# Head groups of the first stream as asides, and half of its early value sums on VectorE

## The edit

The first stream's head groups from the third on (`INLINE` = 2) are asides: `aside_to` runs their parts between VectorE's steps, in windows of their own (`FIRST_WINDOWS`), and their exponentials are asides of ScalarE. The first two groups run in line, in the windows (0, 0) and (0, 8). The score products of two heads are placed together and at earlier steps, the window of tile 1's top-16 lies two steps later, and the second pass's work begins at step 36 instead of 40. Value gathers are issued one by one from step 8, alternately with the next `u` gather, where before eight of them were issued together at step 8. Of the first 40 value rows, those of even picks from 8 on (16 rows) are summed on VectorE instead of TensorE.

```diff
+SECOND = 36
+FIRST_WINDOWS = ((0, 0), (0, 8), (12, 23), (23, 34), (34, 44))
+INLINE = 2
...
 def topk_window(p, i):
...
-    return step_base(p) + FIRST, step_base(p) + FIRST + WIDE
+    return step_base(p) + FIRST_WINDOWS[-1][1] + 2, step_base(p) + FIRST + WIDE + 2
...
+def queries_of(p, h):
+
+    if p:
+        return queries_before(h)
+    return () if h % 2 else tuple(range(2 * h + (2 if h == 2 else 0), 2 * h + 4))
...
-        score = {("sc", h): (0, 0, 5, 11, 15, 19, 24, 29)[h] for h in range(PH)}
+        score = {("sc", h): (0, 0, 5, 5, 12, 12, 18, 18)[h] for h in range(PH)}
...
-    begin, end = step_base(p - 1) + (FIRST if p == 1 else LAG + 2), step_base(p)
+    begin, end = step_base(p - 1) + (SECOND if p == 1 else LAG + 2), step_base(p)
...
-                span(b, b + head, step_base(p) + head + LAG + MERGE_LATE)
+                span(b, b + head, step_base(p) + head + LAG + MERGE_LATE, lambda m: p or m < LAG or m % 2)
...
         def head_window(p, k):
 
-            ends = [AHEAD[p, "sc", h + n - 1] for h, n in head_groups(p)] + [FIRST if p == 0 else step_base(p) + CARRY if carries(p) else step_base(p) - OVER]
+            if p == 0:
+                return FIRST_WINDOWS[k]
+            ends = [AHEAD[p, "sc", h + n - 1] for h, n in head_groups(p)] + [step_base(p) + CARRY if carries(p) else step_base(p) - OVER]
             return ends[k], ends[k + 1]
...
             for m in range(STEPS_IN_ALL):
-                if m == NU:
+                if m == LAG:
                     pool.wait_ge(job_done, JOB[0, "xo", 1] + 1)
-                    for v in range(NV):
-                        gather_values(v)
...
-                if m >= LAG + NV:
+                if m >= LAG:
                     gather_values(m - LAG)
...
+            asides += [(first + (after - first) * 6 // SEGS + 1, group_exps, (0, k)) for k, (first, after) in enumerate(FIRST_WINDOWS) if k]
...
+            asides[:0] = [(0, -k) for k in range(INLINE, len(FIRST_WINDOWS))]
+
+            def aside_steps(p, i, k):
+
+                if i > 0:
+                    return topk_steps(p, i, k)
+                first, after = FIRST_WINDOWS[-i]
+                return first + round((after - first) * k / SEGS)
...
+            def heads_inline(p, k):
+
+                first, after = head_window(p, k)
+                for at, part in enumerate(top_group(p, k)):
+                    peer_to(first + round((after - first) * (at + 1) / SEGS))
...
+                if p == 1:
+                    await_evac(dve, LAST_SC[0])
...
                     if i and not p:
-                        top_group(0, 0)
+                        heads_inline(0, 0)
...
-                for k in range(0 if p else 1, len(head_groups(p))):
-                    top_group(p, k)
-                weigh_group(p, len(head_groups(p)) - 1)
+                for k in range(0 if p else 1, len(head_groups(p)) if p else INLINE):
+                    heads_inline(p, k)
+                if p:
+                    weigh_group(p, len(head_groups(p)) - 1)
```

More of the change, by code:

```diff
@@ L145, in first_tail @@
     for h in range(2, PH):
-        jobs += [(("pq", c), "act", 1, 1) for c in queries_before(h)] + [(("sc", h), "act", 2, 1)]
+        jobs += [(("pq", c), "act", 1, 1) for c in queries_of(0, h)] + [(("sc", h), "act", 2, 1)]
     return jobs
@@ L1391, in trunk @@
                 for h in range(0 if p else 2, PH):
-                    for c in queries_before(h):
+                    for c in queries_of(p, h):
                         project((p, "pq", c), c, hT)
@@ L1586, in trunk, with evac_gated @@
                 n = ncols(g)
+                def evac_gated(some):
+                    for c in some:
+                        evac((p, "u", c), F2[:, c, 0:n], pf((p, "u", c)), ACT.Gelu_apprx_tanh)
                 if p:
@@ L1591, in trunk @@
                         evac((p, "c", c), F1[:, c, 0:n], pf((p, "c", c)))
-                    for c in range(BLK * a, BLK * a + BLK):
-                        evac((p, "u", c), F2[:, c, 0:n], pf((p, "u", c)), ACT.Gelu_apprx_tanh)
+                    evac_gated(range(BLK * a, BLK * a + BLK))
                 if g:
@@ L1727, in trunk @@
                     for k, (h0, some) in enumerate(head_groups(p)):
-                        if k and h == h0 + some - 1:
+                        if p and k and h == h0 + some - 1:
                             group_exps(p, k - 1)
-                k = len(head_groups(p)) - 1
-                peer_to(head_window(p, k)[1] - 1)
-                group_exps(p, k)
+                if p:
+                    k = len(head_groups(p)) - 1
+                    peer_to(head_window(p, k)[1] - 1)
+                    group_exps(p, k)
             for p in range(2 * DEPTH):
@@ L1848, in aside_to @@
                     if not going:
-                        going.append([0, top_k(p, i)])
+                        going.append([0, top_k(p, i) if i > 0 else top_group(p, -i)])
                     k, work = going[0]
-                    if topk_steps(p, i, k) > n:
+                    if aside_steps(p, i, k) > n:
                         return
@@ L2000, in top_group @@
                 h, n = head_groups(p)[k]
[L2001 to L2006, removed]
                 emptied((p, "sc", h + n - 1))
@@ L2022, in top_group @@
                 each(lists, lambda a: dve.max_index(i16[:, a, 0:8], m16[:, a, 0:8], part[a]))
-                breathe()
+                yield
                 if k and carries(p):
@@ L2049, in top_group @@
                 expert_ids(marks, h, n, idx[:, kept, where], layer_of(p)).then_inc(idx_done, n)
-                breathe()
+                yield
                 if k and not carries(p):
                     weigh_group(p, k - 1)
+                if p == 0 and k == len(FIRST_WINDOWS) - 1:
+                    weigh_group(p, k)
+            def heads_inline(p, k):
+                first, after = head_window(p, k)
+                for at, part in enumerate(top_group(p, k)):
+                    peer_to(first + round((after - first) * (at + 1) / SEGS))
             def trunk(p):
```

## The computation

```python
def _peer(h, w_pq, sub_keys, peer_u, peer_v):
    ...
    q = jnp.einsum('td,de->te', t, w_pq).reshape(T, PEER_HEADS, 2, PEER_HALF)
    s = jnp.einsum('thpk,hpnk->thpn', q, sub_keys.astype(q.dtype)).astype(jnp.float32)
    s1, i1 = lax.top_k(s[:, :, 0], PEER_TOPK)
    s2, i2 = lax.top_k(s[:, :, 1], PEER_TOPK)
    cand = (s1[..., :, None] + s2[..., None, :]).reshape(T, PEER_HEADS, PEER_TOPK * PEER_TOPK)
    ...
    top_s, pos = lax.top_k(cand, PEER_TOPK)
    idx = jnp.take_along_axis(cidx, pos, axis=-1).reshape(T, PEER_HEADS * PEER_TOPK)
    g = jax.nn.softmax(top_s, axis=-1).reshape(T, PEER_HEADS * PEER_TOPK).astype(t.dtype)
    ...
        ue = jnp.take(peer_u, ib, axis=0).astype(tb.dtype)
        a = jax.nn.gelu(jnp.einsum('td,ted->te', tb, ue))
        ve = jnp.take(peer_v, ib, axis=0).astype(tb.dtype)
        return jnp.einsum('te,ted->td', gb * a, ve)
```

## Baseline

| | |
|---|---|
| time, median of three runs | 4108.83 us (4105.68 to 4110.06) |
| the profiled execution, its own time | 4111.88 us |
| its span in the profile | 4110.0 us |
| PE busy | 3273.3 us (80%) |
| VectorE (DVE) busy | 2929.3 us (71%) |
| ScalarE (ACT) busy | 1011.5 us (25%) |
| GpSimd (POOL) busy | 2604.4 us (63%) |
| DMA | 1522.37 MB, mean 370 GB/s |
| gathers | 2 x 1152, 1208.11 MB |

### One profiled run, no edit

One profiled execution on the slowest core, in us unless ns is written; L12 is line 12 of the kernel. 1 busy time (PEld: TensorE's weight loads), 2 busy tenths in 40 slices (PEclk: granted clock), 3 DMA queues, 4 the chain that ended last, 5 costly groups with the idle time before them and its releaser, 6 DMA issues. The chain is left out here.

```text
span 4110.0 us, 37140 instructions
## 1 busy us (share of the span) xinstructions
PE 3273.3 (80%) x11224; PEld 1943.7 (47%) x11224; DVE 2929.3 (71%) x5930; ACT 1011.5 (25%) x2939; POOL 2604.4 (63%) x2318
## 2 busy tenths in 40 slices
PE   9999989898789788875848769897868866756666
PEld 6876646665546235664335426564635422212211
DVE  2110589988667878887776789997868776676754
ACT  1001331122422322122223421121313222321233
POOL 0000476676567677787777776777647777777775
PEclk9999999999889899887878969898879989988876
DMA  5445799999999999999999999999999999999998
GB/s 214 153 144 194 261 344 386 377 397 406 377 391 407 384 402 405 402 404 407 410 404 395 407 373 377 404 403 406 409 403 367 393 409 409 407 411 409 409 410 347
DMA packets 462382, 1522.37 MB, mean 370 GB/s; under 512 B 41220, under 2 KB 45604, under 8 KB 462184
## 3 DMA queue, kind: packets, MB, share of 16 engines
q0 software_dynamic: 331776, 1208.11, 74.9%
q1 hardware_dynamic: 130408, 311.90, 20.2%
HBM read 1512.62 MB, written 7.23 MB: 370 GB/s over the span
## 5 line engine op out<-in xcount | busy, mean ns | idle before, releaser
L989 POOL DMA_INDIRECT urow<-in_peer_u_dram,idx x1152 | 1323.3, 1149 | 1051.4 <-DVE idx L1927 440.8
L989 POOL DMA_INDIRECT vrow<-in_peer_v_dram,idx x1152 | 1278.8, 1110 | 437.5 <-issue 316.3
L1057 PE MATMUL ps<-vrow,diag 128*128 128x512 f32 (+1 forms) x2068 | 987.7, 694 | 393.8 <-DMA vrow<-in_peer_v_dram,idx 344.9
L1084 PE MATMUL ps<-RH,W 128*128 128x256 f32 (+1 forms) x4544 | 1174.5, 420 | 120.2 <-DMA W<-in_w_in_dram 46.2
L1084 PEld LDWEIGHTS ps<-RH,W 128*128 128x128 f32 x4544 | 892.0, 198 | 409.9 <-issue 96.3
L1793 DVE CUSTOM_DVE_ANT_0 urow<-urow,T 128x1024 f32<-128x1024 f32 x712 | 869.5, 1224 | 200.4 <-DMA urow<-in_peer_u_dram,idx 152.3
L1809 DVE SCALAR_TENSOR_TENSOR X<-vrow,wts,X 128x1024 f32<-128x1024 f32 x590 | 759.3, 1287 | 114.9 <-issue 95.8
L1057 PEld LDWEIGHTS ps<-vrow,diag 128*128 128x128 f32 (+1 forms) x2068 | 332.1, 195 | 998.5 <-issue 792.3
L1793 DVE CUSTOM_DVE_ANT_0 urow<-urow,ps 128x1024 f32<-128x1024 f32 x376 | 456.4, 1218 | 282.4 <-DMA urow<-in_peer_u_dram,idx 277.8
L1488 ACT ACTIVATE gel<-dots 128x4 f32<-128x4 f32 x288 | 59.0, 205 | 1782.3 <-DVE dots L1793 1759.0
L1084 PE MATMUL ps<-RB,W 128*128 128x256 f32 (+1 forms) x1024 | 253.4, 408 | 6.8 <-DVE RV L2232 3.1
(11 more groups left out here) (271 smaller groups left out, 2309.0 us busy)
## 6 DMA issues: line engine op xcount, KB each, us to landing
W<-in_w_in_dram SPq DMA_DIRECT2D x56, 2048.0 KB, 18.6
W<-in_w_pq_dram SPq DMA_DIRECT2D x16, 2048.0 KB, 18.8
urow<-in_peer_u_dram,idx POOLq DMA_INDIRECT x1152, 15.1
vrow<-in_peer_v_dram,idx POOLq DMA_INDIRECT x1152, 15.2
W<-in_w_a_out_dram SPq DMA_DIRECT2D x8, 2048.0 KB, 19.1
W<-in_w_b_out_dram SPq DMA_DIRECT2D x8, 2048.0 KB, 19.2
W<-in_w_mix_o_dram SPq DMA_DIRECT2D x8, 2048.0 KB, 14.1
W<-in_w_xq_dram SPq DMA_DIRECT2D x8, 2048.0 KB, 18.9
```

Source lines behind the costliest of these rows:

```text
L989: return pool.indirect_dma_start(ring[:, slot, :], None, table, bass.IndirectOffsetOnAxis(ap=idx[:, q % TSLOT, e:e + 1], axis=0))
L1057: o = pe.matmul(out, diag[:, pe_turn[m] % NDIAG, 0:rows], vrow[:, m % NV, b * 512:(b + 1) * 512], start=m in pe_first, stop=m in pe_last)
L1084: m = pe.matmul(pf(name), slot(u)[:, k, c % BLK * P:c % BLK * P + P], src[:, k, 0:ncols(name[0] % 2)], start=(k == 0), stop=(k == KC - 1))
```

## Forecast, written ahead of the run

The prediction took the kernel to be bound by what two gathers per pick move by DMA; gains of 4 + 7 less 1 returned on VectorE made 10 us, so 4099 us, range 4083 to 4115.

## Measured

About level: a run takes 0.34% more time than it did.

The changed kernel takes 4123.02 us (median; 4118.22 to 4131.23) against 4109.49 us: the ratio is 1.0034, 95% interval 1.0027 to 1.0040. It is slower by 0.34%, about 13.5 us; 4099 us was predicted, range 4083 to 4115. The profiled execution took 4127.93 us.

What follows compares the result with a forecast made beforehand.

Steps and rivals of the forecast that it cites:

- what is won or lost reaches the end almost whole: Where the change acts, the DMA binds (403 GB/s at 660 us); what is regained should reach the end almost whole.
- The wait for the second head's expert numbers: POOL's 7.2 us wait should go, numbers coming by step 7 instead of 10; worth about 4 us at 480 us.
- the 7 us that fewer sums on TensorE and the spread head groups should give: First stream: 16 sums leaving PE and spread head groups give half the rest, about 7 us of the remaining 20.
- 1 to 2 us return: VectorE, nearly full at 580 and 600 us, takes 20.6 us more; perhaps 1 to 2 us of loss return there.
- the case against the forecast: Last head windows, late sums, next stage from step 36 meet on full VectorE; some 10 sums exposed; about 4122 us; slower 0.18.

Runs made afterwards that it cites:

- step 44: Changed kernel with all 16 sums on TensorE again and the second pass's work from step 44 instead of 36: 4118.47 us, ratio 1.0022.

## Looking back

### Why the prediction was wrong

The changed kernel is 13.5 us slower, and the main cause is one stop of VectorE, the second pass's value norm, which accounts for 7.8 us. VectorE works its queue in order. At the norm it waits for TensorE to spread the norm's gain and bias, then normalises three tiles, some 10 us, and the stream's dots stand behind it. The change put this stop after 60 of the stream's dots where it had been after 63; the wait grew from 4.6 to 9.25 us, and the end came 5 us later (675.82 against 670.64 us). While VectorE stands there no dots are done, the rings of eight rows fill, the gathers stop and the DMA falls dry (14 GB/s from 675 to 680 us, 404 before).

Moving this stop alone by three picks, with VectorE's order changed and no work, took the wait away and gave back 7.8 us in the changed kernel (4115.20 us). The same move gave 7.8 us with the sums on TensorE (4113.19 instead of 4120.97 us) and 7.3 us with both parts put back (4104.42 instead of 4111.75 us). Three picks, each two gathers of together 1.05 MB at 403 GB/s, are 3 x 2.6 = 7.8 us. That this agrees so closely is partly luck, since each difference is uncertain by some 5 us; the waits that went (9.25, 9.26 and 10.65 us) fit as well, and the runs do not tell the two prices apart.

Some 6 us remain. The traces put them in a second hole, at 600 us. POOL waits 10.85 us there for value sums that stand behind pieces of the second pass's value projection on TensorE, the DMA falls to 222 GB/s (328 before), and the gathers lose 8.5 us from pick 48 to 56. All four kernels with the second pass from step 36 lose 6.9 to 8.5 us there, also with the norm moved, and the five with step 40 at most 1 us. So this hole goes with the early start; what it costs in the end was not measured by itself.

Two parts of the change act on these places, and each alone suffices. Starting the second pass at step 36 moves the stop three picks up the stream and opens the second hole. The 16 sums on VectorE go with a longer stop: from step 40 the gathers lose 14.4 us at it with the sums on VectorE and 7.1 us with them on TensorE. With the start at step 40 alone put back the kernel took 4123.48 us, with the sums alone put back 4120.97 us, with both 4111.75 us, which can hardly be told from the kernel before (ratio 1.0008, 0.9999 to 1.0017).

Point by point:

- That the stream is bound by the DMA and that what is won or lost reaches the end almost whole was right for the changed kernel: 15.1 us late at pick 96, 15.5 us late at the last pick. It is not so in every kernel: with both parts put back the gathers were 6.1 us late at pick 96 and 1.3 us early at the last.
- The wait for the second head's expert numbers, 7.2 us, went as forecast, and the DMA rose from 327 to 392 GB/s at 480 us: 3.2 us of the 4 us forecast. This was given back at once. The query projections of two heads now stand together on TensorE, twice some 14 us of products with the value sums behind them. POOL waits 13.2 us behind the first and 11.6 us behind the second, where its longest wait on TensorE had been 5.8 us. With the second the DMA falls to 258 GB/s at 500 us (338 before), which is 4.0 us:

```profile
493.88 13.98 PE L1094 MATMUL ps<-RH,W 128*128 128x256 f32 x64
507.70 1.05 PE L1409 MATMUL ps<-KV,RV 128*128 128x128 f32 x8
508.59 8.75 PE L1067 MATMUL ps<-vrow,diag 128*128 128x512 f32 x20
```

```profile
510.75 0.94 POOL L1001 DMA_INDIRECT vrow<-in_peer_v_dram,idx  x1 [11.62 <-PE ps L1067]
```

- The step that failed first is the 7 us that fewer sums on TensorE and the spread head groups should give, "half of the rest" of 20 us (7 is a third of 20): over the whole stretch from 440 to 600 us the change won 0.8 us, not 11. It was a share taken of a sum of waits, not the end of any wait that was followed.
- The step that failed most is "1 to 2 us return" from VectorE, 1 us in the sum. The 20.6 us that the 16 sums add there were taken to be nearly all hidden, without asking what stands behind them in the queue. With the second pass from step 40 they cost 11.7 us (4123.48 against 4111.75 us); beside the early start they cost only 2.1 us more (4123.02 against 4120.97 us), so the two losses do not add.
- The earlier start of the second pass had no term in the sum at all, although it was in the case against the forecast. With the sums on TensorE it costs 9.2 us (4120.97 against 4111.75 us).
- The case named as the strongest against the forecast, last head windows, late sums and the second pass's work meeting on a full VectorE, gave 4122 us, and 4123.02 us was measured. Its place was right, its mechanism only in part, and that its time came so near is partly luck: it had some 10 of the 16 sums exposed on a full VectorE, but putting the sums back gave only 2.1 us, and VectorE is even less busy between 600 and 700 us than before (83.75 against 88.71 us). What costs is how long VectorE stands waiting and how few picks are done before it does.

The Trainium skill, in "Perfetto Trace Analysis", section "Optimization Strategy", says to look for the gaps of the most contended engine within its regime and for what releases them. The trace agrees: the hole in the DMA at 675 us leads over POOL's wait of 10.62 us for a dot to VectorE's value norm.

What stays open: the ten early sums and the six late ones, each moved alone, cost about 1.7 and 5.2 us over both parts put back, and the 16 together 11.7; the intervals are too wide to say which of them cost most. By what the sums lengthen the stop is not shown: with all 16 on VectorE the norm rows that TensorE's value projection waits for came 3.5 us later, but with the six late ones alone they came hardly later. No run was made with the paired query projections alone undone, nor one that closes the hole at 600 us alone.

### What to carry to other kernels

Where a stream that binds a kernel is woven with other work in an in-order queue, find the longest stop in the queue, see how much of it is waiting, and count what the stream has done before it: each item fewer costs about the price of the item on the binding resource, here 2.6 us of DMA a pick, as long as the stop's end does not come earlier too. Starting the next stage earlier in the plan helps only if its whole chain gets earlier; starting it later moves its end as well (step 44 took 4118.47 us), and moving the one stop alone was the better lever: with it, and with step 40 and the sums put back, came the only kernel faster than the one before (4104.42 us). Work that is moved to an engine with idle time is not priced by its own duration alone: here the same 16 sums, 20.6 us in all, cost 11.7 us with one place of the next stage and 2.1 us with another.

### What the runs showed of the hardware

In the changed kernel TensorE's granted clock was low where it had less to do. With 16 of the value sums gone from it, TensorE is busy 11.96 of 20 us at 560 us, and the granted clock is 0.57, near the lower of its two levels (1.2 of 2.4 GHz); in the kernel before it was busy 14.87 us there, at 0.99:

```profile
560.00:580.00 20.00, 11.96 (x41) 7.38 (x42) 15.41 (x51) 7.88 (x18) 16.08 (x13) 0.57 0.97 376
```

Two kernels that differ in the 16 sums alone, both with the second pass from step 40, show the same in this stretch: 10.76 us busy and 0.59 with the sums on VectorE, 14.33 us and 0.91 with them on TensorE. The Trainium skill, in "TensorE: Matmul & The Clock Gate", section "What's actually happening", says that the default clock is the throttled one and that activity releases it; the trace agrees.

The value projection began slowly too. In the changed kernel TensorE waited 9.84 us for the norm rows and took 11.37 us for the first 20 products (0.57 us each), where the kernel before took 5.39 us for 12 (0.45 us each): some 2.4 us. But this does not come of the sums alone: with step 40 the first 20 products took 10.32 us with the sums on VectorE, and 10.65 us (7.05 for 12, 3.60 for 8) with them on TensorE. That work taken from TensorE slows the work that stays is therefore not shown, and how much of the 13.5 us the clock is was not measured by itself.
